# A two-layer trunk step: the layers as a loop, or written out one after the other

### Which function is being tuned?

```python
def trunk_layer(x, mod, lp, li, ctx):
    shift1, scale1, gate1, shift2, scale2, gate2 = [mod[:, i, None, :] for i in range(6)]
    h = rmsnorm(x, lp['g_norm1']) * (1 + scale1) + shift1
    mix, new_ctx = token_mixers(h, lp, li, ctx)     # attention A and B, Mamba-2 SSD C, differential attention D
    x = x + gate1 * mix
    h2 = rmsnorm(x, lp['g_norm2']) * (1 + scale2) + shift2
    x = x + gate2 * expert_choice_ffn(h2, lp['w_router'], lp['w_e1'], lp['w_e3'], lp['w_e2'])
    return x, new_ctx

def expert_choice_ffn(x, w_router, w1, w3, w2):
...
    hid = jax.nn.silu(jnp.einsum('becd,edf->becf', xs, w1)) * jnp.einsum('becd,edf->becf', xs, w3)
    yo = jnp.einsum('becf,efd->becd', hid, w2) * gval[..., None].astype(x.dtype)
...
```

### What was edited?

The loops over layers become Python loops, so that each engine's program holds both layers one after the other, with constants in place of the register `li`. A semaphore of a layer now counts on: `each_layer` says by how much one layer raises it, and `now(s, n)` adds the layers before to a wait's value. Some 150 waits get this form; the diff shows a few. The common end of a layer is gone, on the last layer as well. In its place TensorE and GpSimd begin layer two with a wait for the last adds into x (`x_final`), and ScalarE waits for each tile of x before it squares it.

```diff
-        layer_sems = []
-
-        def lsem(name):
-            layer_sems.append(sem(name))
-            return layer_sems[-1]
+        each_layer = {}
+
+        def lsem(name, n):
+
+            s = sem(name)
+            each_layer[s.num] = n
+            return s
...
+            def now(s, n):
+
+                return li * each_layer[s.num] + n
...
-                sp.wait_ge(big, BIG_AT[("up", 3, NT - 1, 1)] + 1)
+                sp.wait_ge(big, now(big, BIG_AT[("up", 3, NT - 1, 1)] + 1))
...
-            def layer_end(li):
-
-                for s in (done_pe, done_act, done_dve, done_pool):
-                    sp.wait_ge(s, li + 1)
-                sp.sem_inc(dummy_sp, 1)
-                sp.sem_clear(range(numbers[0], numbers[-1] + 1))
-                sp.sem_inc(layer_go, 1)
...
-            with sp.Fori(0, DEPTH - 1) as li:
+            for li in range(DEPTH):
                 mixer_weights(li, SLOTS, LOADS0)
                 expert_weights(li)
-                mixer_weights(li + 1, 0, SLOTS)
-                layer_end(li)
-            mixer_weights(DEPTH - 1, SLOTS, LOADS0)
-            expert_weights(DEPTH - 1)
+                if li + 1 < DEPTH:
+                    mixer_weights(li + 1, 0, SLOTS)
...
-            layer_end(DEPTH - 1)
             sp.wait_ge(y_out, 16 * NT)
...
             def mixers(li):
+                if li:
+                    pool.wait_ge(x_final, li * NT)
                 pool.memset(xbc[:, :, :], 0.0).then_inc(pads, 1)
...
-            def layer_end(li):
-                pool.drain().then_inc(done_pool, 1)
-                pool.wait_ge(layer_go, li + 1)
-                pool.sem_inc(dummy, 1)
...
-            with pe.Fori(0, DEPTH) as li:
+            for li in range(DEPTH):
                 count[0] = 0
...
+                if li:
+                    pe.wait_ge(x_final, li * NT)
                 bs = [bank(("row", 0, h)) for h in range(2)]
...
-                pe.drain().then_inc(done_pe, 1)
-                pe.wait_ge(layer_go, li + 1)
-                pe.sem_inc(dummy_pe, 1)
...
-            with act.Fori(0, DEPTH) as li:
-                nbig[0] = own[0] = roots[0] = 0
-
-                for t in range(NT):
+            for li in range(DEPTH):
+                nbig[0] = roots[0] = 0
+
+                for t in range(NT):
+                    if li:
+                        act.wait_ge(x_final, (li - 1) * NT + t + 1)
                     A(xn[:, t, :], x[:, t, :], ACT.Square, accum_out=st[:, 4, t:t + 1]).then_inc(act_sq, 1)
...
-            with dve.Fori(0, DEPTH) as li:
-                nbig[0] = own[0] = norms[0] = sqs[0] = taken_sq[0] = 0
+            for li in range(DEPTH):
+                nbig[0] = norms[0] = sqs[0] = taken_sq[0] = 0
...
                 dve.wait_ge(x_final, NT * (li + 1))
-                dve.sem_inc(dummy_dve, 1)
-                dve.drain().then_inc(done_dve, 1)
-                dve.wait_ge(layer_go, li + 1)
                 dve.sem_inc(dummy_dve, 1)
```

More of the change, by code:

```diff
@@ L154 @@
 BIG_BY = dict(BIG)
+TAKEN = {e: sum(1 for _, by in BIG if by == e) for e in ("act", "dve")}
 def taken_by(name):
@@ L347, in trunk_kernel @@
         sel_ready = sem("sel16_ready")
-        done_pe, done_act, done_dve, done_pool = (sem(f"done_{e}") for e in ("pe", "act", "dve", "pool"))
-        layer_go = sem("layer_go")
-        dummy, dummy_pe, dummy_act, dummy_dve, dummy_sp = (sem(f"passed_{e}") for e in ("pool", "pe", "act", "dve", "sp"))
+        dummy, dummy_dve, dummy_sp = (sem(f"passed_{e}") for e in ("pool", "dve", "sp"))
         y_out = sem("y_out")
@@ L431, in trunk_kernel @@
[L431 to L435, removed]
+        each_layer = {}
[3 more added lines that the diff above has]
+            return s
+        pads = lsem("pads", 1)
+        big = lsem("big_ready", len(BIG))
+        big_act = lsem("big_taken_act", TAKEN["act"])
@@ new lines, in trunk_kernel @@
+        big_dve = lsem("big_taken_dve", TAKEN["dve"])
+        big_of = {"act": big_act, "dve": big_dve}
+        mod1 = lsem("mod_ready", 2)
+        act_sq = lsem("squares_ready", 27)
+        sq_free = lsem("squares_used", 6)
+        var_ready = lsem("variance_ready", 8)
+        root_ready = lsem("root_ready", 8)
+        xn_ready = lsem("xn_ready", 6)
+        ab_ready = lsem("ab_ready", 1)
+        d_ready = lsem("d_ready", 1)
+        dt_abs = lsem("dt_abs", 1)
+        dt_log = lsem("dt_log", 1)
@@ new lines, in trunk_kernel @@
+        dt_done = lsem("dt_done", 1)
+        lam_dot = lsem("lam_dot", 1)
+        lam_exp = lsem("lam_exp", 1)
+        conv_sum = lsem("conv_sum", 4)
+        conv_out = lsem("conv_out", 4)
+        s_ready = lsem("scores_ready", 24)
+        m_ready = lsem("max_ready", 24)
+        aff_in = lsem("aff_in", 2)
+        aff_exp = lsem("aff_exp", 2)
+        w1hot = lsem("expert_hot", NE)
+        p_ready = lsem("probs_ready", 24)
+        w_ready = lsem("diffprobs_ready", 24)
+        pt_ready = lsem("probsT_ready", 24)
@@ new lines, in trunk_kernel @@
+        pts_ready = lsem("probsT_sbuf", 24)
+        pv_ready = lsem("pv_ready", 24)
+        o_ready = lsem("o_taken", 24)
+        bo_ready = lsem("branch_ready", 2)
+        merged = lsem("merged", 18)
+        ssd_small = lsem("ssd_small", 1)
+        seg_ready = lsem("masked_ready", 6)
+        dec_exp = lsem("decays_ready", 6)
+        ssd_exp = lsem("ssd_exp", 1)
+        mt_ready = lsem("mt_ready", 3)
+        h_in = lsem("h_in", 1)
+        x_ready = lsem("x_ready", 3)
+        aff_ready = lsem("aff_ready", 2)
@@ new lines, in trunk_kernel @@
+        mask_ready = lsem("mask_ready", 2)
+        hot_ready = lsem("hot_ready", 2)
+        xc_ready = lsem("xcur_ready", NE)
+        h3_ready = lsem("h3_ready", NE + 1)
+        silu_ready = lsem("silu_ready", NE)
+        hid_ready = lsem("hid_ready", NE)
+        ht_ready = lsem("hidT_ready", NE)
+        hts_ready = lsem("hidT_sbuf", NE)
+        yp_ready = lsem("yo_psum", NE)
+        sg_ready = lsem("sgT_ready", NE + 1)
+        sgs_ready = lsem("sgT_sbuf", NE + 1)
+        yo_ready = lsem("yo_sbuf", NE + 1)
@@ new lines, in trunk_kernel @@
+        sty_ready = lsem("tile_products", 6)
+        st0_taken = lsem("states_taken", 1)
+        y_taken = lsem("tile_taken", 3)
+        u_ready = lsem("gated_outputs", 3)
+        sc_ready = lsem("prompt_hot", 2)
+        gath = lsem("gathered", 16)
+        last_out = lsem("prompt_projected", 2)
+        gath_act = lsem("gath_taken_act", 8)
+        gath_dve = lsem("gath_taken_dve", 8)
+        closed = lsem("sums_closed", 6)
+        act_step = sem("act_step")
+        dve_step = sem("dve_step")
@@ L446, in _ @@
         def _(sp):
+            li = 0
+            def now(s, n):
+                return li * each_layer[s.num] + n
             sp.dma_start(cs[:, :, :], cvecT).then_inc(in_cond, 16)
@@ L617, in _, with now @@
             parameters(0, first=True)
-            with pool.Fori(0, DEPTH - 1) as li:
+            for li in range(DEPTH - 1):
                 mixers(li)
-                pool.wait_ge(big_dve, taken_by(("lgP",))[1])
+                pool.wait_ge(big_dve, now(big_dve, taken_by(("lgP",))[1]))
                 parameters(li + 1)
-                layer_end(li)
-            mixers(DEPTH - 1)
-            layer_end(DEPTH - 1)
+            li = DEPTH - 1
+            mixers(li)
         @block.tensor
         def _(pe):
+            li = 0
+            def now(s, n):
+                return li * each_layer[s.num] + n
             owed = []
@@ L658, in bank @@
                     by, value = taken_by(BIG[n - 4][0])
-                    pe.wait_ge(big_of[by], value)
+                    pe.wait_ge(big_of[by], now(big_of[by], value))
                 return banks[n % 4]
@@ L721, in widths @@
                         if k == 0:
-                            pe.wait_ge(xn_ready, NT)
+                            pe.wait_ge(xn_ready, now(xn_ready, NT))
                         b = bank((name, k))
@@ L767, in _ @@
                 pe.wait_ge(params, (li + 1) * 64)
-                pe.wait_ge(conv_out, 4)
+                pe.wait_ge(conv_out, now(conv_out, 4))
                 for t in range(NT):
@@ L811, in state_products @@
                 def state_products(t):
-                    pe.wait_ge(mt_ready, t + 1)
+                    pe.wait_ge(mt_ready, now(mt_ready, t + 1))
                     if t == 1:
-                        pe.wait_ge(st0_taken, 1)
+                        pe.wait_ge(st0_taken, now(st0_taken, 1))
                     elif t == 2:
-                        pe.wait_ge(y_taken, 1)
+                        pe.wait_ge(y_taken, now(y_taken, 1))
                     b = banks[4]
@@ L829, in state_products @@
                     if t:
-                        pe.wait_ge(y_taken, t)
+                        pe.wait_ge(y_taken, now(y_taken, t))
                     for h in range(4):
@@ L864, in _ @@
                 ab_unit(5)
-                pe.wait_ge(h_in, 1)
+                pe.wait_ge(h_in, now(h_in, 1))
```

(157 more changed lines are left out.)

187 lines of the change are left out of this document (62 added, 125 removed).

### What did one profiled run look like?

How to read it: one execution, slowest core, us unless ns; L and a number is a source line. 1 busy time by engine, 2 the same in 40 slices (tenths; PEclk the granted TensorE clock), 3 DMA queues, 4 the chain that set the end, 5 groups by cost and what they waited for, 6 DMA issues and landing times.

```text
span 1960.5 us, 19419 instructions
## 1 busy us (share of the span) xinstructions
PE 1825.1 (93%) x7670; PEld 815.1 (42%) x7670; DVE 489.4 (25%) x1223; ACT 358.5 (18%) x924; POOL 49.3 (3%) x91
## 2 busy tenths in 40 slices
PE   5999999999799999998879999999997999999987
PEld 3564444444433333432345544444443343334322
DVE  1252322454411101100022523225533010101001
ACT  2232322231300000100023222222223010001000
POOL 2100000000300000000000000000000000000000
PEclk8999999999899999999989899999998999999999
DMA  9264321224699999999955453202337999999997
GB/s 374 108 244 172 134 80 28 108 86 172 220 398 430 419 431 431 429 431 429 425 222 188 164 203 103 91 19 106 124 134 266 389 430 422 431 430 429 431 429 314
DMA packets 65538, 532.95 MB, mean 272 GB/s; under 512 B 6752, under 2 KB 6880, under 8 KB 41408
## 3 DMA queue, kind: packets, MB, share of 16 engines
q1 hardware_dynamic: 62320, 527.59, 66.1%
q0 software_dynamic: 3152, 4.47, 0.7%
HBM read 529.16 MB, written 2.88 MB: 271 GB/s over the span
## 4 chain that ended last, share of the span: by engine, by line
PE 76%; DMA 14%; DVE 5%; ACT 3%; issue 1%; SPq 0%; ACTq 0%; DVEq 0%
PE bank L634 68%; DMA ring<-in_w_e 13%; PE bank_pair L634 4%; PE bank L643 4%; DMA ring<-in_w_ada 1%; ACT scr L1626 1%; DVE x L2238 0%; DVE scr L1962 0%; ACT xn L1415 0%; ACT scr L1553 0%; DVE xn L1690 0%; DVE scr L1863 0%; ACT scr L1622 0%; DVE scr L1716 0%; ACT scr L1613 0%
## 5 line engine op out<-in xcount | busy, mean ns | idle before, releaser
L634 PE MATMUL bank<-ring,hT 128*128 128x512 f32 (+2 forms) x1376 | 578.4, 573 | 2.8 <-DVE hT L1700 2.6
L634 PE MATMUL bank<-ring,scr 128*64 128x512 f32 (+1 forms) x2176 | 526.1, 598 | 36.2 <-DMA ring<-in_w_e 21.0
L634 PEld LDWEIGHTS bank<-ring,hT 128*128 128x128 f32 x1376 | 257.0, 192 | 264.1 <-issue 251.1
L634 PE MATMUL bank<-scr 128*64 128x512 f32 (+4 forms) x1600 | 328.9, 541 | 2.0 <-DVE scr L2226 1.1
L634 PEld LDWEIGHTS bank<-ring,scr 128*64 128x64 f32 (+1 forms) x2176 | 174.4, 142 | 356.5 <-issue 306.1
L634 PEld LDWEIGHTS bank<-scr 128*64 128x64 f32 (+2 forms) x1600 | 119.4, 149 | 199.8 <-issue 198.3
L1624 ACT ACTIVATE scr<-bank 128x512 f32<-128x512 f32 x32 | 19.1, 597 | 672.6 <-PE bank L634 672.6
L2222 DVE TENSOR_TENSOR scr<-scr,bank 128x512 f32<-128x512 f32 x32 | 22.0, 688 | 465.9 <-ACT scr L1624 465.9
L643 PE MATMUL bank<-cst,scr 128*128 128x128 f32 (+1 forms) x506 | 84.5, 287 | 35.6 <-ACT scr L1626 24.9
L643 PEld LDWEIGHTS bank<-cst,scr 128*128 128x128 f32 (+1 forms) x506 | 59.6, 157 | 98.3 <-issue 77.6
L634 PE MATMUL bank<-ring,csw 128*32 128x512 f32 x384 | 50.7, 673 | 28.7 <-DMA ring<-in_w_ada 19.7
(11 more groups left out here) (247 smaller groups left out, 1084.5 us busy)
## 6 DMA issues: line engine op xcount, KB each, us to landing
ring<-in_w_e SPq DMA_DIRECT2D x124, 2048.0 KB, 17.9
scr<-in_w_e SPq DMA_DIRECT2D x64, 2048.0 KB, 16.7
ring<-in_w_ada SPq DMA_DIRECT2D x24, 2048.0 KB, 9.4
ring<-in_w_in SPq DMA_DIRECT2D x20, 2048.0 KB, 8.5
ring<-in_w_out SPq DMA_DIRECT2D x4, 2048.0 KB, 8.7
ring<-in_w_in SPq DMA_DIRECT2D x4, 1552.0 KB, 13.6
ring<-in_w_in SPq DMA_DIRECT2D x4, 1536.0 KB, 8.9
ring<-in_w_br SPq DMA_DIRECT2D x4, 1024.0 KB, 4.9
```

Source lines behind the costliest of these rows:

```text
L634: ins = pe.matmul(out, lhsT, rhs, start=start, stop=stop, **kw)
```

### What were the times without the change?

| What | us |
|---|---|
| median of 3 runs | 1963.3 |
| lowest and highest | 1961.65, 1963.66 |
| the profiled execution's own time | 1962.26 |
| its span in the trace | 1960.5 |
| TensorE matmuls busy | 1825.1 (93% of the span) |
| VectorE busy | 489.4 (25%) |
| ScalarE busy | 358.5 (18%) |
| GpSimd busy | 49.3 (3%) |

### Faster or slower?

About level: a run takes 0.17% less time than it did.

| | before | after |
|---|---|---|
| median of 20 runs, us | 1963.51 | 1960.06 |
| lowest and highest, us | 1960.38, 1967.21 | 1956.99, 1963.46 |
| span of the profiled execution, us | 1960.5 | 1958.1 |
| last add into x of layer one ends, us | 983.98 | 986.54 |
| from there to the first adaLN matmul, us | 7.04 | 0.05 |

The ratio is 0.9983 (95% interval 0.9976 to 0.9989): 3.4 us faster, between 2.2 and 4.7 us. 8.3 us were forecast.

What follows compares the result with a forecast made beforehand. It took the chain of waits between the layers, and the stores at the kernel's end, as bounds; 6.8 + 1 + 0.5 = 8.3 us saved gave 1955.0 us, with 1951.5 to 1958.0 us in 8 cases of 10.

Steps and rivals of the forecast that it cites:

- the landing of the fourth of layer two's first weight loads: Between the layers: the last of four adaLN weight loads was put as landing at about 990.5 us.
- this hardly holds them: First adaLN product of layer two: matmuls started at 984.2 us reach the fourth load at 991.4 us, after its landing.
- the 7.8 us that the forecast put on the seam: Where the layers meet: 6.8 us from TensorE's earlier start plus 1 us from a higher clock.
- the way back in the program: Between the layers: some 6.2 us from the go to the first instruction are the return to a loop body's top.
- TensorE was to start 6.8 us earlier: Start of layer two: TensorE waits for the last add alone and starts at about 984.2 us, 6.8 us earlier.
- The clock was to give 1 us: After the gap between the layers: the clock of 0.69 should be higher with a shorter gap, saving 1 us.
- 0.5 us from constant waits and addresses: End of the kernel, where stores bound the time: constant waits and addresses save perhaps 0.5 us.
- The way to a slower kernel: Between the layers: the 6.58 us are instruction fetching, straight code pays again, giving 1970 us; slower by over 0.2%: 0.04.

### Why was the prediction wrong?

The step that failed is the landing of the fourth of layer two's first weight loads (the adaLN weights). It was put at about 990.5 us, 6.5 us after the last add into x, and TensorE at these weights 0.9 us later, with the conclusion "this hardly holds them". In fact the load lands 9.0 us after the add: 9.02 and 9.03 us in two profiles of the changed kernel, 9.00 us in a run with the common end put back. TensorE, which came to its second layer 7 us earlier as forecast, stood 3.18 us in one profile and 1.96 us in the other before this load.

That is the main cause of the small gain. With only this load cut to a quarter (its other rows left out), the written-out kernel took 1955.32 us, ratio 0.9950 (0.9934 to 0.9967), where the change alone gives 0.9983 (0.9976 to 0.9989). The stretch from the last add to the first projection of layer two, 25.05 and 23.15 us in two profiles of the loop, shrank to 20.58 and 19.18 us by the change and to 17.00 us with the one load cut. By the means the change gives 4.2 us there, which agrees with 3.4 us of the time (2.2 to 4.7); without the wait it would give 7.1 us, near the 7.8 us that the forecast put on the seam, the place where the layers meet.

The mistake was one of reading. A window that showed a full queue from 980 to 990 us was taken to say when the last load lands. The loads were taken to be issued from 952.97 to 973.60 us, but 973.60 us is the end of the last issuing instruction, which runs for 6.00 us; the fourth load was issued at 967.6 us. The trace of the kernel before has its landing (line 453, window 967.3 to 969 us):

```profile
L453 SPq DMA_DIRECT2D ring<-in_w_ada x1: 6000/6000/6000, 967.6 to 967.6; - x1
...
DMA to landing us min/median/max: 26.7/26.7/26.7
```

That is 994.3 us, 10.3 us after the add in the loop, and not 990.5 us. In the changed kernel the four loads are issued at 955.5, 959.3, 964.2 and 970.2 us, each as its slot comes free, and take 24.7, 26.0, 26.2 and 25.4 us to land. So they land in the order of their issue, 5.1 to 5.2 us apart, which is what 2 MB take at the 409 GB/s of this stretch: each stands in line behind those issued before it. The Trainium skill says on its page "DMA: Bandwidth & Descriptors", section "Queues, rings and completion order", that on each DMA engine descriptors are consumed in ring order; these landings agree. The issue of the fourth load hangs on the last expert's matmuls, not on the seam, so an earlier start of TensorE cannot hasten it.

Point by point:

- The seam was said to cost the loop 6.2 us for the way back in the program, not for the common end: right. With drains, reports and go put back into the straight program (without the clearing of the semaphores), TensorE started 0.62 us after the last add and the kernel took 1960.38 us, ratio 0.9978 (0.9965 to 0.9991), as much as without them.
- TensorE was to start 6.8 us earlier: right, 6.99 us (0.05 us after the add instead of 7.04 us).
- The weights were to hold it hardly: wrong, as told.
- The clock was to give 1 us: it gave some 0.2 us. The 64 matmuls of the first adaLN product, without their waits, take 9.57 and 8.74 us in two profiles of the loop and 9.00 and 8.97 us in two of the changed kernel. The loop's matmuls begin at a clock of 0.50, those of the changed kernel at 1.00, but there the clock falls to 0.50 a little later, for some 3.4 us: behind the wait for the load in one profile, where the last 16 matmuls took 3.44 us instead of 1.92 us, and 1 us after the start, before any wait, in the other.
- 0.5 us from constant waits and addresses: not seen at the end of the kernel. The adds of the last layer end 3.3 us before the kernel's end in the loop (1957.21 of 1960.5 us) and in the straight program (1954.80 of 1958.1 us). From the first projection of layer two to the end the loop takes 951.5 and 952.3 us, the straight program 951.0 and 951.3 us, too close to tell.
- The way to a slower kernel, that straight code pays the same fetch of instructions again: it did not come. The straight program starts its second layer without any such gap.

One rival is only in part answered: that the straight program is slower in layer one. It rested on an end of that layer 2.56 us later in its profile (986.54 instead of 983.98 us). The loop alone, profiled twice, differs there by 2.24 us (983.98 and 986.22 us), and equal matmuls differ by the granted clock: early in layer one the same 16 matmuls took 1.92 us in the loop's profile and 3.64 us in the other. But over all profiles the straight programs end layer one later on average, at 984.90 to 990.56 us in five (mean 987.5) against 983.98 to 986.22 us in three of loops (mean 984.8). Whether some of these 2.6 us belong to the program stays open; no run isolates it.

### What carries over to other kernels?

Before a gap is counted as a gain, ask for each input of the work behind it when it is there, from its own issue and the length of the line it stands in; a window in which the queue is full does not say when one load lands. An engine that starts earlier on data of a saturated queue gains only up to the landing: here 7 us earlier gave about 4. The turn of the loop over a layer cost TensorE 6.6 us here with the queue full of weights and 3.8 us with it nearly idle; the common end of the layer took 0.6 us, which went into the wait for the fourth load and did not show in the time.

### What did the runs show of the hardware?

- The way back to the top of the loop body took TensorE 6.58 and 6.61 us after the go in two profiles of the kernel before, with 386 and 394 GB/s of weights in the queue, and 3.80 us when the four weight loads were cut to a quarter and the queue was nearly idle. Instruction packets move in this gap (one on one instruction queue and two on another). That they wait behind the weights is a likely reading; only the dependence on the loads was shown. With the queue nearly idle they move 1.0 to 1.3 us after the go, and TensorE starts 2.5 us behind them; what fills these 2.5 us is not shown. The Trainium skill states on its page "Runtime: NRT & Kernel Launch", section "Instruction fetch mechanics", that a taken branch to code that is not on hand forces a fetch by DMA before execution goes on; this case agrees with it, with 3.8 to 6.6 us for the turn of a layer-long loop on TensorE.
- This explains a part of what the loop gained from short loads, 4.6 us by its medians (ratio 0.9976, 0.9962 to 0.9990): the way back is 2.8 us shorter. From the last add to the end of the span the loop takes 973.6 us with short loads, 976.5 and 975.5 us with whole ones; the rest of the 4.6 us stays open.
- TensorE's clock fell to 0.50 for some 3.4 us near the start of layer two in each of the five profiles of straight programs. TensorE had stood idle for 2.0 to 2.6 us before it began the layer. In four of them the clock fell 0.9 to 1.4 us after that beginning, before any wait for a load; in one it fell during a wait of 3.18 us, after the first 48 matmuls had run at 1.00. So that wait alone is not shown to be the cause. Waits of 1.96 and 1.37 us in two of the four were followed by matmuls at 1.00.
